# Starting part of the expert down-projection loads from ScalarE's DMA queue instead of SyncE's

## The edit

In the steady and later groups, the down pair of the second, third and fourth expert (units 10, 16 and 22, where they can be loaded as a pair) is no longer issued by SyncE. ScalarE issues it, on its own queue, while it works on the expert before: after that expert's second sigmoid and before its copy of the expert's result. The wait for the slots, the bytes, the destination and the semaphore are the same. In the steady groups that is three pairs of a group; in the later groups the units lie one slot over, unit 22 isn't loaded as a pair, and two pairs of a group move. It makes 12 loads of 4 MB in all. SyncE skips them and goes on to the next.

```diff
+        def columns(v, e, o, n):
+            ...                              # moved here from SyncE's block, unchanged
+        def load_pair(eng, kind, v, e):
+
+            s = slot_of(kind, v)
+            eng.dma_start(ring[:, s * WIDE:(s + 2) * WIDE], columns(v, e, 0, 2 * WIDE).rearrange("e p n -> p (e n)"))\
+                .then_inc(first_round.late_ld[s], 16)
+
+        def by_act(kind, v):
+
+            return kind in ("steady", "later") and v >= UPE and v % UPE == 4 and wide(kind, v)
...
                 for v in range(per):
                     if is_held(kind, v):
                         continue
+                    if by_act(kind, v):
+                        continue
                     if wide(kind, v):
                         slot_left(v)
                         slot_left(v + 1)
-                        load_pair(kind, v, n * EG + v // UPE)
+                        load_pair(sp, kind, v, n * EG + v // UPE)
...
                         act.activation(sg_sb, g_sb, ACT.Sigmoid,
                                        scale=ALPHA).then_inc(z.sg_ready, 1)
+                    v = UPE * (j + 1) + 4
+                    if j + 1 < EG and by_act(kind, v):
+                        act.wait_ge(z.h_full, k * 2 * EG + (2 * j + 2))
+                        load_pair(act, kind, v, n * EG + j + 1)
                     act.wait_ge(z.y_full, k * EG + (j + 1))
                     copy(y, pt[2][:]).then_inc(z.y_ready, 1)
```

More of the change, by code:

```diff
@@ L412, in arrival @@
             return first_round.late_ld[s], count
+        def columns(v, e, o, n):
+            m, q = ORDER[v % UPE]
+            if m == 2:
+                return A["w_down"][bass.ds(e, 1), :, q * WIDE + o:q * WIDE + o + n]
+            return A["w_gate_up"][bass.ds(e, 1), :, (2 * q + m) * WIDE + o:(2 * q + m) * WIDE + o + n]
+        def load_pair(eng, kind, v, e):
[4 more added lines that the diff above has]
+            return kind in ("steady", "later") and v >= UPE and v % UPE == 4 and wide(kind, v)
         block = ctx.enter_context(nc.Block())
@@ L443, in _ @@
             sp.dma_start(h[:, 0, :], xt_src[:, 0, :]).then_inc(ld_x[0], 16)
[L446 to L457, removed]
             def load(kind, v, e, piece=0, count=1):
```

## The program it belongs to

```python
h = h + hybrid_mixer(rms_norm(h, norm1_g), ...)
h = h + memory_cross_attention(rms_norm(h, norm2_g), mem, ...)
h = h + moe_ffn(rms_norm(h, norm3_g), ...)        # top 4 of 32 experts
return rms_norm(h, final_norm_g)

def expert_block(args):                           # inside moe_ffn, for each expert e
    xb, e = args
    glu = xb @ w_gate[e] + b_gate[e]
    lin = xb @ w_up[e] + b_up[e]
    return clamped_swiglu(glu, lin) @ w_down[e] + b_down[e]
```

## Baseline

| | before |
|---|---|
| time, median of 3 | 1230.04 us (1229.63 to 1230.52) |
| profiled execution's own time | 1229.61 us |
| its span | 1227.9 us |
| granted TensorE clock, mean | 0.987 |
| PE busy | 1153.6 us (94%) |
| DVE busy | 410.9 us (33%) |
| ACT busy | 261.3 us (21%) |
| SyncE's queue (q1) | 454.05 MB, 88.6% of 16 engines' span |
| ScalarE's queue (q10) | 1.07 MB, 0.2% |

### Its profile

The page is one execution under the profiler, slowest core; times in us unless marked ns, Lnnn a source line. Parts: engine busy times, 40 slices in busy tenths (PEclk is TensorE's granted clock), DMA queues, the critical chain, the costliest instruction groups (busy, mean ns, idle before and its releaser), DMA issues.

```text
span 1227.9 us, 16018 instructions
## 1 busy us (share of the span) xinstructions
PE 1153.6 (94%) x6690; PEld 575.5 (47%) x6690; DVE 410.9 (33%) x803; ACT 261.3 (21%) x451; POOL 18.7 (2%) x39
## 2 busy tenths in 40 slices
PE   9999999999999999898899997999988898899896
PEld 8888989887533333233234332432333233224331
DVE  5788573665421222122222112212212122122112
ACT  6556464364400110010001000100100010001001
POOL 2000000000000000000000000000000000000000
PEclk9999999999999999999999999999999999999999
DMA  7765525986799999999999999999999999999996
GB/s 293 268 221 188 190 89 187 384 310 246 270 428 428 434 434 428 431 430 434 430 431 425 425 425 431 431 428 429 432 433 429 431 428 437 428 432 429 425 421 260
DMA packets 30410, 458.46 MB, mean 373 GB/s; under 512 B 3616, under 2 KB 3632, under 8 KB 6288
## 3 DMA queue, kind: packets, MB, share of 16 engines
q1 hardware_dynamic: 28944, 454.05, 88.6%
q0 software_dynamic: 832, 2.51, 0.6%
q10 hardware_dynamic: 576, 1.07, 0.2%
HBM read 456.57 MB, written 1.05 MB: 373 GB/s over the span
## 4 chain that ended last, share of the span: by engine, by line
PE 60%; DMA 32%; SPq 2%; DVE 2%; ACT 2%; issue 1%; ACTq 0%; DVEq 0%
DMA ring<-in_w_gate_up 24%; PE bank L1969 21%; PE bank L1993 10%; DMA ring<-in_w_down 7%; PE bank L1540 5%; PE bank L1517 4%; PE sums L1517 3%; PE sums L1540 3%; PE sums L1922 3%; SPq L466 2%; PE bank L1912 2%; PE bank L1626 2%; PE sums L1626 2%; PE bank L1984 1%; PE sums L1566 1%
## 5 line engine op out<-in xcount | busy, mean ns | idle before, releaser
L1969 PE MATMUL bank<-ring,reg_a 128*64 128x512 f32 x2000 | 455.0, 606 | 36.2 <-DMA ring<-in_w_gate_up 35.5
L1969 PEld LDWEIGHTS bank<-ring,reg_a 128*64 128x64 f32 x2000 | 143.2, 139 | 314.4 <-issue 262.7
L1993 PE MATMUL bank<-ring,reg_ol 128*64 128x512 f32 x1024 | 228.9, 599 | 10.5 <-DMA ring<-in_w_down 9.3
L1434 DVE TENSOR_TENSOR masks<-bank,bT 128x256 f32<-128x256 f32 x64 | 27.2, 424 | 438.6 <-PE bank L1984 438.5
L1993 PEld LDWEIGHTS bank<-ring,reg_ol 128*64 128x64 f32 x1024 | 76.0, 138 | 141.7 <-issue 131.2
L662 ACT ACTIVATE reg_t<-bank 128x512 f32<-128x512 f32 x64 | 38.2, 597 | 426.9 <-PE bank L1969 229.1
L1012 DVE SCALAR_TENSOR_TENSOR ring<-ring 128x2048 f16<-128x2048 f32 x47 | 107.4, 2290 | 46.9 <-ACT ring L680 46.7
L967 ACT ACTIVATE masks<-masks 128x256 f32<-128x256 f32 x64 | 26.7, 417 | 334.3 <-DVE masks L1435 334.3
L680 ACT ACTIVATE ring<-ring 128x2048 f16<-128x2048 f32 x47 | 89.3, 1908 | 21.4 <-PE bank L1626 7.9
L1421 DVE COPY reg_t<-bank 128x512 f32<-128x512 f32 x32 | 22.1, 691 | 168.1 <-PE bank L1969 168.1
L1922 PE MATMUL sums<-reg_t,reg_g 64*128 64x512 f32 x256 | 69.8, 634 | 6.3 <-ACT reg_t L662 6.3
(11 more groups left out here) (326 smaller groups left out, 880.5 us busy)
## 6 DMA issues: line engine op xcount, KB each, us to landing
ring<-in_w_gate_up SPq DMA_DIRECT2D x42, 4096.0 KB, 29.8
ring<-in_w_down SPq DMA_DIRECT2D x21, 4096.0 KB, 30.0
ring<-in_w_gate_up SPq DMA_DIRECT2D x33, 2048.0 KB, 28.6
ring<-in_w_dense SPq DMA_DIRECT2D x47, 1024.0 KB, 5.6
ring<-in_w_down SPq DMA_DIRECT2D x16, 2048.0 KB, 29.1
ring<-in_w_gate_up SPq DMA_DIRECT2D x16, 1024.0 KB, 19.5
ring<-in_w_down SPq DMA_DIRECT2D x10, 1024.0 KB, 26.3
annex<-in_w_gate_up SPq DMA_DIRECT2D x4, 512.0 KB, 8.2
```

The source lines that it names most:

```text
L1434: link2(dve.tensor_tensor(g_sb, up[:, 0], bias[0], ALU.add))
L1969: ins = mm(pt[nh][col:col + 64, :], xg[:, c, j * SLOTS:(j + 1) * SLOTS], w[:, i * 512:(i + 1) * 512], start=(c == 0), stop=(c == C - 1))
L1993: ins = mm(pt[2][64 * nh:64 * nh + 64, :], actT[:, 4 * i + c, :], w[:, nh * 512:(nh + 1) * 512], start=(i == 0 and c == 0), stop=(i == 1 a ...
```

## Timing with the edit

The edit hardly moved the run time (+0.18%).

| | before | after |
|---|---|---|
| time, median of 10 runs | 1229.95 us (1229.44 to 1230.52) | 1232.19 us (1229.25 to 1234.57) |
| ratio | | 1.0018, 95% interval 1.0009 to 1.0026 |
| profiled execution's own time | 1229.61 us | 1230.37 us |
| its span | 1227.9 us | 1228.6 us |
| granted TensorE clock, mean | 0.987 | 0.978 |

The change costs 2.2 us, and single runs now spread over 5.3 us where they spread over 1.1 us. The profiled execution is one of the quicker ones: it shows 0.7 us of the loss.

What follows compares the result with a forecast made beforehand. The prediction took the kernel to be bound by transfers where the change acts. With 0 us for bytes, 0 for rate and perhaps 0.5 us for disturbed order, it forecast 1230.5 us, range 1227.5 to 1238.

Steps and rivals of the forecast that it cites:

- The kernel is bound by transfers, and no idle share is there to fill: Where the change acts, DMA engines are busy throughout at 430 and 431 GB/s: 0 us for bytes, 0 for rate.
- The down pair starts at once and shares the engines with the gate pairs, which land up to 9.7 us later: At the moved loads, equal shares delay the gate pairs TensorE needs first by up to 9.7 us; down pairs land earlier.
- ScalarE's issue, 3 us later, doesn't empty the engines: At the moved loads, issue about 3 us later leaves engines busy: a pair needs 9.7 us, two others lie ahead.
- TensorE's slack, and the held and last groups, wholly on SyncE's queue, let it catch up: After late gate pairs, TensorE recovers through 4 us of slack per expert and the groups without moved loads.
- the 4 us an expert of the prediction: TensorE's claimed slack per expert: about 25 us of work against 29.2 us of transfers.
- One to two pairs stay outstanding, so the engines stay full: Slots come free later, but one to two 4 MB pairs stay issued and unfinished, so the DMA engines never empty.
- The sum: Whole kernel: 0 us for bytes, 0 for rate, perhaps 0.5 us for disturbed order; 1230.5 us predicted.
- 0.5 us for the disturbed order: Cost of the changed order of loads at the ends, put at perhaps 0.5 us.
- the way to a slower time: Late gate pairs idle TensorE some 10 us; engines run dry 1 us at each of 12 pairs: 1242 us; slower 0.28.

## Looking back

### Why the prediction was right on the whole, and where its reasoning was not

The main cause, shown: a moved load, the last down pair of the second steady group, overtakes the gate pair that TensorE needs before it. TensorE ends the steady groups late and stays late through the held group. At the entry of the later groups the DMA engines then run out of issued bytes, and in a stretch of transfers at full rate lost bytes are lost time. With ten of the twelve pairs moved, all but the last pair of each steady group, the kernel took 1230.00 us (ratio 0.9999, interval 0.9991 to 1.0008); with only that last pair moved it took 1236.03 us (1.0042, interval 1.0028 to 1.0056). The whole change took 1232.19 us, 1.0018 of before. Both steady groups' last pairs were put back or moved together; that it is the second group's is read from the trace with those pairs alone: TensorE was 2.6 us late just before that load was issued (down matmuls at 614.77 us for 612.18) and 9.4 us late after it.

- *The kernel is bound by transfers, and no idle share is there to fill.* Right. Both queues together move 431 to 434 GB/s where one moved 430 to 431, so nothing could be gained. The Trainium skill, "DMA: Bandwidth & Descriptors", section "Issuing engines are not separate DMA queues", says that loads started by different engines run on the same 16 DMA engines and interleave. The trace agrees: 51.2% and 49.0% of them for the two queues while both had work.
- *The down pair starts at once and shares the engines with the gate pairs, which land up to 9.7 us later.* Right, in mechanism and size: with only the last pair of the steady groups moved, the gate pair landed 10.1 us late and TensorE began it 9.4 us late, and over the whole change its longest wait for a gate pair went from 3.3 to 9.3 us.
- *ScalarE's issue, 3 us later, doesn't empty the engines.* Right: with SyncE issuing the twelve pairs just as late, in the old order, the kernel took 1230.08 us (interval 0.9994 to 1.0012).
- *TensorE's slack, and the held and last groups, wholly on SyncE's queue, let it catch up.* For the held group this step failed. Being on one queue doesn't help a group that TensorE itself paces. Three of the held group's 24 units were already in SBUF; the other 44 MB take 102 us at 430 GB/s (an estimate), and TensorE had no slack: it was busy for 104.35 of the 105 us from 650 to 755 us before the change, and waited for a transfer once, 0.28 us. By SyncE's issues TensorE frees slots 5.2 us late near the start of the held group and 3.1 us late at its end in the change's trace; in that of the last pair alone it is 10.5 us and 8.4 us. Even the 2.1 us made up are mostly not slack: the kernel before had a spell at half clock in that group (0.91 granted from 725 to 745 us), and these two traces had none (1.00). There 12.3 us lay between two of SyncE's issues that lay 10.6 us apart in both. Elsewhere too the slack was less than the 4 us an expert of the prediction: in the steady groups before the change TensorE was busy for 56.78 of 60 us, which leaves 1.6 of 29.2.
- *One to two pairs stay outstanding, so the engines stay full.* It failed at one place only. That number was the usual depth, taken from the median 30 us to landing. At the entry of the later groups TensorE frees nothing for 20 us, and before the change 2.5 MB, 0.6 of a pair, was ahead of the next load. By the traces, a load 1.6 us late there lost nothing (ten pairs moved); 3.8 us late it lost 1.5 us of transfers (the whole change), 8.7 us late 5.4 us (the last pair alone), 9.3 us late 5.4 us (the six steady pairs). So the loss begins somewhere between 1.6 and 3.8 us, under the 5.8 us that the bytes ahead would last: with the last pair alone moved the rate fell over some 3 us before it was nothing. 48 matmuls added to the kernel before, at the start of the held group and with no load moved, made it 1234.74 us; in the traced run that load was 12.4 us late, and 188 GB/s were moved from 780 to 790 us where it had been 446.
- *The sum.* The term "0.5 us for the disturbed order" measured 2.2 us. In the traces it is lost at that one entry, and not in twelve small pieces, as the way to a slower time had it. The six pairs of the later groups alone cost nothing (1229.93 us, interval 0.9989 to 1.0007), though each of them overtakes too. In the second and third later groups no load had found less than 7.0 MB ahead before the change, so there was no second weak place; and TensorE catches up: in the change's trace its gate pair was 10.7 us late at 924.62 us, and SyncE's load at the next group's entry 3.2 us late, at 1005.28 us.

What stays open. The traced run of the change is a quick one: its load at the weak place came 3.8 us late, the next load 6.0 us late, and it lost 1.5 us of transfers there; how much of that is either load's isn't separated. That its slower runs (up to 1234.57 us) lose more at the same place is inferred from the traces of the kernels with parts of the change, not seen. Nor is it settled why the whole change costs less than its steady part alone (1233.81 us) or the last pair alone. One trace of each suggests that TensorE, already late from earlier pairs, lets the last gate pair share for less time: it lands 6.4 us late in the whole change (637.94 us for 631.57) and 10.1 us late with the last pair alone (641.63). Spells of half clock add to the lateness in some runs. Of the ten runs of the change the five slower ones, from 1232.77 us on, have a mean granted clock of 0.973 to 0.975 and the five quicker ones 0.977 to 0.982; whether the lower clock is a cause of their time or comes of the hole isn't shown. A low mean alone costs nothing: with ten of the twelve pairs moved a run took 1229.40 us at 0.976.

### What to carry to other kernels

Splitting one ordered stream of loads over two queues gives no rate when the DMA engines are full; it lets a later load overtake an earlier one. Before you let the consumer be late, follow the lateness forward: through every stage that the consumer paces, where it can't be made up, to the place where the fewest bytes are ahead, and compare it with that depth, not with the usual one; here a lateness of two thirds of that depth already cost. Where a stage of the consumer's own pace comes next, the last loads ahead of it are those to keep in order.

### What the runs showed of the hardware that was not expected

- TensorE's granted clock fell after the longer waits: with the whole change a gate pair's matmuls took 9.62 us instead of 7.09 after a wait of 8.06 us, with 0.51 granted from 920 to 930 us, which is mostly the lower level, 1.2 of 2.4 GHz. The mean over the traced run fell from 0.987 to 0.978. With the later groups' pairs alone it was 0.986 and the time that of before.
- It also fell with no wait ahead of it: in the kernel before, 0.91 was granted from 725 to 745 us in the held group, with TensorE busy for all of the 20 us and no wait for a transfer over 0.3 us since 650 us. Two of the three traces that lost over 5 us of transfers, that of the six steady pairs and that of the added matmuls, had such a spell in that group too (0.83 and 0.90).
- At the entry of the later groups TensorE idles 5.3 to 7.4 us with no releaser that the profile shows, in every kernel here. It is part of what makes that place the weak one; what it is wasn't tried.
